# Token pipeline of a two-layer backbone kernel: transposes of a tile placed ahead of a later tile's output projection, modulation first in the lists, stream tiles loaded during the recurrence's end

**Trace summary.** One profiled execution on the slowest core, in us unless ns is written; L12 is line 12 of the kernel. 1 busy time (PEld: TensorE's weight loads), 2 busy tenths in 40 slices (PEclk: granted clock), 3 DMA queues, 4 the chain that ended last, 5 costly groups with the idle time before them and its releaser, 6 DMA issues.

```text
span 1229.8 us, 22803 instructions; the slowest of 8 cores (1213.1 to 1229.8 us)
## 1 busy us (share of the span) xinstructions
PE 1029.6 (84%) x7568; PEld 538.8 (44%) x7568; DVE 671.5 (55%) x1079; ACT 714.3 (58%) x1108; POOL 479.8 (39%) x549
## 2 busy tenths in 40 slices
PE   0568998799999999949977777676689888899998
PEld 0234444455555556614433435344344444444443
DVE  0438788243443443335567879785565665343455
ACT  0157887799989999918776878762243443211100
POOL 2035556211111000003276665663467777332233
PEclk9879999899999999969998979795799999999999
DMA  9961210474554000020050110009952230910068
GB/s 176 159 135 52 69 52 18 53 101 54 78 68 64 2 2 1 2 35 1 1 50 4 12 17 2 1 6 167 189 153 104 103 103 35 165 24 1 1 205 290
DMA packets 58484, 84.79 MB, mean 69 GB/s; under 512 B 17409, under 2 KB 43649, under 8 KB 58241
## 3 DMA queue, kind: packets, MB, share of 16 engines
q0 software_dynamic: 40848, 33.75, 20.7%
q1 hardware_dynamic: 17522, 49.59, 13.6%
HBM read 100.30 MB, written 16.79 MB: 95 GB/s over the span
## 4 chain that ended last, share of the span: by engine, by line
PE 59%; DVE 10%; ACT 9%; DMA 8%; issue 7%; POOL 5%; ACTq 0%; DVEq 0%; POOLq 0%; SPq 0%
PE psum L551 13%; PE psum L540 7%; PE psum L775 6%; PE psum L823 5%; PE psum L837 4%; PE psum L808 4%; PE psum L758 4%; DMA arena<-ada_w 3%; PE psum L511 3%; DMA arena<-x 3%; PE psum L631 3%; PE psum L604 2%; PE psum L622 2%; PE psum L613 2%; DMA arena<-odd_w_in 1%
## 5 line engine op out<-in xcount | busy, mean ns | idle before, releaser
L954 ACT ACTIVATE arena<-psum 128x1024 bf16<-128x1024 f32 x288 | 270.9, 1051 | 22.7 <-PE psum L540 22.1
L551 PE MATMUL psum<-arena 128*128 128x129 bf16 x2304 | 186.4, 222 | 9.6 <-DVE arena L1228 7.0
L551 PEld LDWEIGHTS psum<-arena 128*128 128x128 bf16 x2304 | 132.4, 98 | 80.5 <-issue 80.2
L511 PE MATMUL psum<-arena 128*128 128x512 bf16 x544 | 125.4, 390 | 0.0
L540 PE MATMUL psum<-arena 64*128 64x512 bf16 x576 | 113.9, 389 | 2.2 <-ACTq L463 1.3
L1537 POOL TENSOR_TENSOR arena<-arena 128x4 f32<-128x4 f32 x16 | 20.3, 1272 | 210.7 <-DVE arena L1254 210.7
L775 PE MATMUL psum<-arena 128*128 128x512 bf16 x384 | 88.2, 387 | 17.0 <-ACT arena L1083 17.0
L604 PE MATMUL psum<-arena 128*128 128x512 bf16 (+1 forms) x320 | 80.3, 401 | 10.8 <-ACT arena L972 9.4
L1695 POOL TENSOR_TENSOR arena<-arena 128x512 bf16<-128x512 f32 (+1 forms) x40 | 48.8, 1221 | 90.3 <-ACT arena L1021 90.3
L511 PEld LDWEIGHTS psum<-arena 128*128 128x128 bf16 x544 | 54.0, 101 | 63.6 <-issue 6.6
L1228 DVE COPY arena<-psum 128x390 f32<-128x390 f32 (+1 forms) x48 | 21.9, 513 | 99.0 <-PE psum L551 99.0
(11 more groups left out here) (199 smaller groups left out, 1969.3 us busy)
## 6 DMA issues: line engine op xcount, KB each, us to landing
arena<-x SPq DMA_DIRECT2D x48, 512.0 KB, 4.4
arena<-ada_w POOLq DMA_DIRECT2D x12, 1024.0 KB, 13.2
x<-arena SPq DMA_DIRECT2D x16, 512.0 KB, 3.1
out<-arena SPq DMA_DIRECT2D x16, 512.0 KB, 5.8
arena<-odd_w_in POOLq DMA_DIRECT2D x7, 1024.0 KB, 31.3
arena<-even_w_in POOLq DMA_DIRECT2D x6, 1024.0 KB, 50.9
arena<-even_w_in POOLq DMA_DIRECT2D x12, 256.0 KB, 8.2
arena<-ada_b SPq DMA_DIRECT2D x8, 256.0 KB, 6.6
```

The source lines that it names most:

```text
L511: ins = pe.matmul(bank(b), lhsT=hT[:, k, t * 128:(t + 1) * 128], rhs=wA[:, k, g * 512:(g + 1) * 512], start=(k == 0), stop=(k == 7))
L551: ins = pe.matmul(acc(m, t)[:, 0:129], lhsT=Et[n % 3][:, m, t * 128:(t + 1) * 128], rhs=vaug[:, j, h, 0:129], start=(j == 0 and s % 3 == 0 ...
L954: act.activation(out=Et[n % 3], in_=psum[:, b:b + 2, :], func=AF.Exp).then_inc(sem["expd"], 1)
```

**Starting point.**

| | us |
|---|---|
| median of 3 runs (lowest, highest) | 1231.44 (1227.93, 1252.16) |
| profiled execution, own time | 1230.9 |
| profiled execution, span of the slowest core (3) | 1229.8 |
| spans of all eight cores | 1213.1 to 1229.8 |
| PE busy in the span | 1029.6 (84%) |
| DVE, ACT, POOL busy | 671.5, 714.3, 479.8 |
| mean granted TensorE clock of core 3 | 0.935 of full speed |

**Reference program.**

```python
# end of the even layer
y = jnp.concatenate([attn_out(o_al) * silu(pl[3]), hgrn_out(o_bl) * silu(pl[8])], axis=-1)
x_new = x + gate * jnp.matmul(y, w_out)
...
# odd layer
shift, scale, gate = adaln(c[:, None, :], ada_w, ada_b)
p = split_cols(jnp.matmul(modulate(x, norm_g, shift, scale), w_in), ODD_SPLITS)
x_new = x + gate * odd_mix(p, v_g, w_s, b_s, conv_w, w_out)

def modulate(t, gain, shift, scale):
    return rms_norm(t, gain) * (1 + scale) + shift

def odd_mix(p, v_g, w_s, b_s, conv_w, w_out):
    u, v, g_c, b_gate, c_gate, h_d, g_d = p
    u = gelu(u)
    v = rms_norm(gelu(v), v_g)
    vc = v.reshape(bn, n // 128, 128, 4, 128)
    s = einsum('gts,bcsgd->bctgd', w_s, vc) + b_s.T[:, :, None]
    o_c = u * s.reshape(bn, n, 512) * silu(g_c)
    o_d = b_gate * short_conv(c_gate * h_d, conv_w) * silu(g_d)
    return jnp.matmul(concatenate([o_c, o_d], axis=-1), w_out)
```

**Patch.** In the 19 slots of the pipeline, TensorE's list has `normed_transposed(s - 2)` ahead of `out0(s)`; VectorE's list has `modulated(s - 1)` ahead of `v_normed(s - 3)` and `gated(s)`; ScalarE's square of the stream tile stands after the tanh of the gate and no longer before it; GpSimd makes `xm1` of tile s - 1 before it adds x to tile s. The buffers `xin` and `xg` lie elsewhere (over buffers of the recurrence that are free once its last gates are made), and the first three loads of x wait for those gates alone (`kgp` and `qgd` at 40) and no longer for the end of the stage.

```diff
@@ -222,6 +222,7 @@
     kgtok = [AR.bf16(18, 128), AR.bf16(18, 128)]
     Tst = [AR.bf16(16, 128), AR.bf16(16, 128)]
     Zr = [AR.f32(8, 128), AR.f32(8, 128)]
+    off_bt = AR.top
     bt_ms = [AR.f32(512), AR.f32(512)]
 
     bt_g = [AR.f32(4, 129), AR.f32(4, 129)]
@@ -263,9 +264,6 @@
     h1T = AR.ap[:, P_TOP:P_TOP + 14336].bitcast(BF16).rearrange("p (a r) -> p a r", a=2)[:, :, 0:4 * SEQ].rearrange("p a (k c) -> p a k c", c=SEQ)
     AR.top = off_kg0 + 1408 + 2048
     wDa = AR.bf16(2, 8, 512)
-    PIPE = AR.top
-    xin = [AR.f32(D) for _ in range(3)]
-    xg = [AR.f32(D), AR.f32(D)]
     off_xs = AR.top
     xs = AR.f32(D)
     xm1 = [AR.bf16(D), AR.bf16(D)]
@@ -286,7 +284,12 @@
     c_vn = [AR.bf16(512), AR.bf16(512)]
     c_y = [AR.bf16(512), AR.bf16(512)]
     c_junk = wsF.rearrange("p g c -> p (g c)")
-    cvt = [AR.f32(512), AR.f32(512)]
+
+    PIPE = off_bt - 2 * D - 4
+    assert AR.top <= PIPE and off_bt + 3 * D <= off_ge
+    AR.top = off_bt - 2 * D
+    xg = [AR.f32(D), AR.f32(D)]
+    xin = [AR.f32(D) for _ in range(3)]
     bsg = [AR.f32(512), AR.f32(512)]
     assert AR.top <= NW - 2
 
@@ -295,7 +298,8 @@
     assert AR.top <= 8 * NT // 2
     AR.top = PIPE
     zb = [AR.f32(SEQ + 2) for _ in range(2)]
-    assert AR.top <= off_xs
+    cvt = [AR.f32(512), AR.f32(512)]
+    assert AR.top <= off_bt + 3 * D
     AR.top = off_xs
     d_sgd = [AR.f32(512), AR.f32(512)]
 
@@ -416,16 +420,19 @@
         sp.dma_start(out=G1, in_=rows_d[1].partition_broadcast(128)).then_inc(sem["k_rows"], 16)
         sp.dma_start(out=gain1, in_=ng_d[1].partition_broadcast(128)).then_inc(sem["k_rows"], 16)
         sp.dma_start(out=Sh1, in_=rows_d[0].partition_broadcast(128)).then_inc(sem["k_rows"], 16)
-        q.wait_ge(sem["stage"], 15)
         sync_odd(sp, q)
 
     def sync_odd(sp, q):
         def load_x(t):
             sp.dma_start(out=xin[t % 3], in_=x_d[t * 128:(t + 1) * 128, :]).then_inc(sem["n_x1"][t % 3], 16)
 
+
+        q.wait_ge(sem["kgp"], 40)
+        q.wait_ge(sem["qgd"], 40)
         load_x(0)
         load_x(1)
         load_x(2)
+        q.wait_ge(sem["stage"], 15)
         sp.dma_start(out=wsF, in_=ws_d).then_inc(sem["k_con"], 16)
         sp.dma_start(out=bsT, in_=bs_d).then_inc(sem["k_con"], 16)
         sp.dma_start(out=vgS, in_=vg_d.partition_broadcast(128)).then_inc(sem["k_con"], 16)
@@ -839,13 +846,13 @@
                 ins.then_inc(sem["p_mm"], 1)
 
         for s in range(19):
+            if 0 <= s - 2 < 16:
+                normed_transposed(s - 2)
             if s < 16:
                 out0(s)
             if s == 0:
 
                 q.wait_ge(sem["stage"], 15)
-            if 0 <= s - 2 < 16:
-                normed_transposed(s - 2)
             if s == 18:
                 conv_in(0)
             if 0 <= s - 3 < 16:
@@ -1090,14 +1097,15 @@
                 q.wait_ge(sem["c_v"], t + 1)
                 q.wait_ge(sem["c_vn"], t - 1)
                 act.activation(out=c_gv[t % 2], in_=bank(3), func=AF.Gelu).then_inc(sem["c_gv"], 1)
-            if s < 16:
-
-                q.wait_ge(sem["x_a"], s + 1)
-                act.activation(out=sqj, in_=xin[s % 3], func=AF.Square, scale=D ** -0.5, accum_out=means[:, s, 0, 0:1]).then_inc(sem["x_sq1"], 1)
             if 0 <= t < 16:
                 q.wait_ge(sem["c_g"], t + 1)
                 q.wait_ge(sem["c_gp"], t - 1)
                 act.activation(out=c_sg[t % 2], in_=bank(4), func=AF.Tanh, scale=0.5).then_inc(sem["c_gu"], 1)
+            if s < 16:
+
+                q.wait_ge(sem["x_a"], s + 1)
+                act.activation(out=sqj, in_=xin[s % 3], func=AF.Square, scale=D ** -0.5, accum_out=means[:, s, 0, 0:1]).then_inc(sem["x_sq1"], 1)
+            if 0 <= t < 16:
                 q.wait_ge(sem["c_u"], t + 1)
                 q.wait_ge(sem["c_y"], 4 * (t - 1))
                 act.activation(out=c_gu[t % 2], in_=bank(5), func=AF.Gelu).then_inc(sem["c_gl"], 1)
@@ -1438,12 +1446,12 @@
             dve.scalar_tensor_tensor(out=c_sg[p], in0=c_sg[p], scalar=1.0, in1=bank(4), op0=ALU.add, op1=ALU.mult).then_inc(sem["c_sg"], 1)
 
         for s in range(19):
+            if 0 <= s - 1 < 16:
+                modulated(s - 1)
             if 0 <= s - 3 < 16:
                 v_normed(s - 3)
             if s < 16:
                 gated(s)
-            if 0 <= s - 1 < 16:
-                modulated(s - 1)
             if s == 2:
                 q.wait_ge(sem["k_con"], 64)
                 dve.tensor_scalar(out=wsT, in0=wsF, scalar1=0.5, scalar2=None, op0=ALU.mult).then_inc(sem["k_G"], 1)
@@ -1580,15 +1588,15 @@
                 q.wait_ge(sem["c_sg"], t + 1)
                 q.wait_ge(sem["c_gl"], t + 1)
                 pool.tensor_tensor(out=c_gu[t % 2], in0=c_gu[t % 2], in1=c_sg[t % 2], op=ALU.mult).then_inc(sem["c_gp"], 1)
-            if s < 16:
-                q.wait_ge(sem["x_g"], s + 1)
-                q.wait_ge(sem["n_x1"][s % 3], 16 * (s // 3 + 1))
-                pool.tensor_tensor(out=xin[s % 3], in0=xin[s % 3], in1=xg[s % 2], op=ALU.add).then_inc(sem["x_a"], 1)
             t = s - 1
             if 0 <= t < 16:
                 q.wait_ge(sem["x_mod"], t + 1)
                 q.wait_ge(sem["T_mm"], t - 1)
                 pool.tensor_tensor(out=xm1[t % 2], in0=xs, in1=Sh1, op=ALU.add).then_inc(sem["x_m"], 1)
+            if s < 16:
+                q.wait_ge(sem["x_g"], s + 1)
+                q.wait_ge(sem["n_x1"][s % 3], 16 * (s // 3 + 1))
+                pool.tensor_tensor(out=xin[s % 3], in0=xin[s % 3], in1=xg[s % 2], op=ALU.add).then_inc(sem["x_a"], 1)
             if s < 18:
                 cols = slice(0 if s < 16 else 1, 2 if s >= 2 else 1)
                 q.wait_ge(sem["x_sq1"], min(s + 1, 16))
```

More of the change, by code:

```diff
@@ L1092, in scalar_odd @@
                 act.activation(out=c_gv[t % 2], in_=bank(3), func=AF.Gelu).then_inc(sem["c_gv"], 1)
+            if 0 <= t < 16:
+                q.wait_ge(sem["c_g"], t + 1)
+                q.wait_ge(sem["c_gp"], t - 1)
+                act.activation(out=c_sg[t % 2], in_=bank(4), func=AF.Tanh, scale=0.5).then_inc(sem["c_gu"], 1)
             if s < 16:
@@ L1097, in scalar_odd @@
             if 0 <= t < 16:
-                q.wait_ge(sem["c_g"], t + 1)
-                q.wait_ge(sem["c_gp"], t - 1)
-                act.activation(out=c_sg[t % 2], in_=bank(4), func=AF.Tanh, scale=0.5).then_inc(sem["c_gu"], 1)
                 q.wait_ge(sem["c_u"], t + 1)
```

**Effect.** Change in run time: -0.64%.

The changed kernel took 1223.0 us (median of 6 runs, lowest 1219.98) against 1230.38 us of the kernel before (median of 6). The ratio is 0.9936, with an interval of 0.9916 to 0.9957, so 5 to 10 us less.

The account below looks back on a forecast made before the run. TensorE bounds a tile at 10.82 us before; after, a loop from the inverse root through modulation, projection and square bounds it at 10.25. Sum: 1231.4 - 7.4 (tiles) - 1.3 (early loads) = 1222.7 us; predicted 1223, between 1214 and 1232.

Parts of the forecast that it names:

- The mechanism in the tiles: Token pipeline, odd layer: out0 covers ScalarE's 1.02 us copy, then a loop from the inverse root sets 10.25 us a tile.
- the gain of the tiles: Token pipeline: 0.57 us saved in each of 13 tiles, 7.4 us in all.
- early loads: Pipeline start: first x tile held the first add until 875.02, out0's gating ends at 873.6; loading early gives 1.3 us.
- The second loop: Each tile, from inverse root through modulation, v norm, spatial, projection, tanh and square: 10.3 us by pieces, taken as 10.25.
- TensorE's own terms: One tile before the change: projection 5.34, out0 3.45, transposes 0.46 and 0.22, idle some 1.1, given as 10.82 us.
- the hole: TensorE idle some 1.1 us a tile before the projection, while ScalarE copies the transposed tile; 11.3 us in ten tiles.
- the 9.7 us that it would allow: Each tile with the transposes ahead of out0: TensorE alone would allow 10.82 - 1.13 = 9.7 us.
- VectorE and GpSimd exclude each other: Each tile: their fp32 operations seem to exclude each other, so the modulation ends 2.3 us after the inverse root.
- No new wait: Pipeline start: x loads share DMA engines with out0's weights, which have 13 us in hand; no added waiting expected.
- The way to the other side: Each tile: square of v and v norm meet GpSimd's adds, lengthening the loop by up to 0.8 us; 1235 us.

**Why the prediction came out as it did.**

The forecast was 1223 us for 1231.4, and 1223.0 was measured, a ratio of 0.9936 (0.9916 to 0.9957). The mechanism in the tiles was right. The sum came out close in part by luck: it had put the gain of the tiles 1.3 us too low and a gain of 1.3 us on early loads that is not there, and it had no term for a start that became 2.7 us longer.

**The main cause.** The change takes the wait for ScalarE's copy of the transposed tile off TensorE, since an output projection now runs meanwhile, and a loop through GpSimd, VectorE, TensorE and ScalarE takes over at 10.03 us a tile in place of 10.82. From the first input projection to the convolution the median core took 153.6 us instead of 162.4. With the new order of the lists alone, the loads of x late as before, the ratio was 0.9946 (0.9929 to 0.9964), nearly all of the gain.

**Both halves are needed.** With TensorE's transposes moved alone the kernel took 1267.8 us, 3.1% more. GpSimd still made the transposes' input only after its x add, which waits for the output projection, so that projection waited for itself: 11.77 us a tile where the clock stayed up, 13.46 where it fell, 13.0 to 13.3 in the mean. With only the modulation moved ahead, and TensorE's list as before, it took 1234.2 us, with 10.81 us a tile.

**The second loop.** It was forecast at 10.25 us a tile, from the inverse root through modulation, v norm, spatial, two thirds of the projection, tanh and square, and the chain after names just these, in this order. It measured 10.03 us. Most of the difference lies in three terms: the square began 0.49 us after the tanh did, where 0.6 was put in, it took 1.15 us and not 1.25, and the part of the projection was 3.48 us and not 3.6. The forecast counted 0.57 us in 13 tiles, 7.4 us. On core 1 the twelve periods from the second projection to the fourteenth saved 9.45 us, 0.79 each. The period ahead of them saved 0.2, and the one behind them gave back 1.0, where TensorE waits 3.77 us for the v norm instead of 2.31. That leaves 8.7. TensorE's own terms, as the forecast lists them, make only 10.6 of the 10.82 us: the chain has 1.34 us between the transposes and the projection, where the hole was put at 1.1. Nothing hangs on it, as TensorE's own loop no longer sets the pace; the 9.7 us that it would allow are not tested.

**VectorE and GpSimd exclude each other**, as the forecast assumed. The modulation, begun 0.21 us after GpSimd's gate product of 1.27 us, took 2.14 us; without company it takes 1.28. It grew by 0.86 us, where 1.06 us of the gate product were left. The square of v, begun 0.95 us after GpSimd's x add of 2.34 us, took 1.94 us, where 0.69 is its time elsewhere: 1.25 more, with 1.39 left of the add. So the later one waits for nearly all of the rest of the other. The Trainium skill, page "SBUF — State Buffer", section "Who interferes with whom", says that a VectorE instruction with two inputs in SBUF contends with a GpSimd instruction that reads SBUF, and calls the shared pair of ports an exclusive lock; by that rule, the trace agrees.

**The early loads, the step that failed.** The sum gave them 1.3 us. With the loads and the new buffer places alone, and all lists as before, the ratio was 1.0017 (0.9995 to 1.0038), and the first projection came 19.8 us after the first output projection, as before. The term was read from the slowest core, where the first x add waited 1.2 us for its load. Three of eight cores did so; on the other five the load had landed before the gating ended, and the add began 1.44 us after the start of the gating in either kernel. No new wait came from the loads, as forecast: the output projection's weights, which share the DMA engines with them, landed 25.4 to 32.4 us after their issue in the changed kernel, over its eight cores, instead of 20.0 to 27.0, and nobody waited for them.

**The start, the term that was missing.** The first projection now comes 22.5 us after the first output projection, not 19.8. The transposes of tile 0, which wait for the whole norm, now bar TensorE's way to out0(2), which ran during that wait before: 5.45 us of stall, and then out0(2) in 5.70 us at a granted clock of 0.63, where on core 1 of the kernel before it took 3.61 us. With the first slots put back in the old order the 2.7 us came back, but only 0.4 of them were left at the convolution, and the time was 1223.7 us, no less. So the term is real where it stands, and little of it reaches the end.

**The sum.** On core 1, which is among the short ones in both profiles, first output projection to convolution went from 182.1 to 176.2 us: 8.7 gained in the tiles, 2.7 lost at the start. By the means of the eight cores it went from 183.6 to 176.8, 6.8 us less. The measured ratio makes 7.9 us, between 5.3 and 10.3, so no further gain has to be looked for. One profile of a slowest core does not settle the last microsecond: after, the slowest is core 6, whose pipeline took an ordinary 176.1 us, but started last of the eight (870.6), and after it TensorE stood 3.1 us for convolution weights still in transfer.

**The way to the other side** did not come. The square of v and the v norm do fall in with GpSimd's adds, but the square of v is the one that waits there (1.94 us), and the chain shows it off the loop; the v norm holds xm1 up, 2.67 us instead of 2.34, and xm1 is off the loop too.

**What to carry to other kernels.**

Ahead of moving one engine's work forward to fill a hole, follow what makes its input: the list of the engine that makes it has to be moved along, or the hole comes back larger, as a loop through the very work that was to fill it. Price the loop that takes over, by its pieces, and not only the hole that closes. Look at the first and last slots on their own, and at all cores before a wait seen on the slowest is put into a sum; a start that is mended counts only if the work behind it can use it.

**What the runs showed of the hardware.**

- A short gap can cost more than its length. With the transposes moved alone TensorE waited 2.1 us for nearly every tile, and in 84 of 104 tiles, 13 on each of eight cores, the output projection behind it ran with a lowered clock: on core 7, granted 0.69, 5.16 us instead of 3.45. So it spent part of it at the lower of the two levels (1.2 instead of 2.4 GHz). In the kernel before, a hole of 1.1 us a tile left the clock at 1.00 in every tile. The Trainium skill, page "TensorE: Matmul & The Clock Gate", Part 1, says that the clock is gated by how busy the array has been recently, down to half; the rows agree, as the transposes behind the stall of 5.45 us ran at 0.50.
- The length of a gap alone does not decide. In 20 of those 104 tiles the clock stayed at 1.00 behind the same wait. A stall of 3.8 us near the pipeline's end was followed by the full clock on five of eight cores of the changed kernel, and by a lower one on three; with the first slots in the old order it was lower on all eight, and with only the modulation ahead a projection there took 7.90 us instead of 5.34. What decides is open.
- Loads of x issued some 34 us earlier, 1.5 MB of them beside 5 MB of weights, went with a later landing of the output projection's 2 MB of weights, 28 us after the issue in place of 25 by the medians of eight cores, one profile each. They moved the end of the recurrence not at all: 34.8 to 35.3 us from the last gate product to the first output projection on all cores of both kernels.
